# First transfers one behind the other, and the first attention scores in other PSUM banks

### What does this kernel compute?

```python
x = x + hybrid_mixer(rms_norm(x, g_mix), ...)      # one input projection, 1024 -> 6 x 512 columns
x = x + memory_cross_attention(rms_norm(x, g_xattn), rms_norm(mem, g_mem), ...)
x = x + conv_ffn(rms_norm(x, g_ffn), ...)
return rms_norm(x, g_final)

# hybrid_mixer:
q, k, v, gate_b, gate_c, x_in = split(h @ w_in)
# 8 heads x 64: three dilated causal windows (128,1), (512,4), (2048,16), a bias by distance on the
# logits, the three outputs merged by their softmax denominators
attn = num / den
conv = gate_b * causal_dwconv(gate_c * x_in, w_short_conv)
mixed = concat([rms_norm(attn, g_attn_out), rms_norm(conv, g_conv_out)])
return mixed @ w_out
```

### Which lines change?

Five things change:

- POOL issues the load of V's weights, waits until it has landed, issues K's, scales its share of block 0, waits until K's have landed, and issues Q's. B, C and X follow behind the scaling of blocks 2, 3 and 4 (before: Q, B, C, X behind blocks 2, 3, 4 and 5).
- SyncE waits until x of block 0 has landed ahead of issuing block 1's.
- In context blocks the sums of squares of the next block, and all that hangs on them, stand behind the first two value groups instead of behind all (two or three) of them.
- The attention's scores and outputs use other banks: the score banks are those whose pairs the last B, C and X groups of the projection don't use.
- The exponential of `xtab`, and the wait for its load, stands ahead of batch 8 instead of ahead of batch 0.

Nine small buffers also move by 64 bytes.

```diff
--- before.py
+++ after.py
@@ -101,13 +101,13 @@
     w_in3 = [v3(sb(f"w_in{g}", 85504 + 8192 * g, 8 * 512, BF16), 8) for g in range(6)]
     xs = [sb(f"xs{i}", 134656 + 12672 * i, 8 * MAXN) for i in range(2)]
     hN = [sb(f"hN{i}", (160000, 167424)[i], 8 * MAXN, BF16) for i in range(2)]
-    vst = [sb(f"vst{i}", off, 512, BF16) for i, off in enumerate((166336, 173760, 174784, 199296, 200320, 201344, 202368, 203392))]
-    c_sb = sb("c_sb", 175808, MAXN)
-    ub = v3(sb("ub", 177408, 4 * 400), 4)
-    t1 = sb("t1", 183808, MAXN)
-    rstd1 = sb("rstd1", 185408, MAXN)
-    wm3 = [v3(sb(f"wm{i}", 187008 + 4096 * i, 8 * 256, BF16), 8) for i in range(2)]
-    memn = sb("memn", 195200, 8 * 256, BF16)
+    vst = [sb(f"vst{i}", off, 512, BF16) for i, off in enumerate((166336, 173760, 174784, 199360, 200384, 201408, 202432, 203456))]
+    c_sb = sb("c_sb", 175872, MAXN)
+    ub = v3(sb("ub", 177472, 4 * 400), 4)
+    t1 = sb("t1", 183872, MAXN)
+    rstd1 = sb("rstd1", 185472, MAXN)
+    wm3 = [v3(sb(f"wm{i}", 187072 + 4096 * i, 8 * 256, BF16), 8) for i in range(2)]
+    memn = sb("memn", 195264, 8 * 256, BF16)
     memn3 = v3(memn, 8)
 
     V4 = v3(sb("V4", 85504, 22 * 512, BF16), 176)
@@ -236,7 +236,7 @@
         vs = [("V", t_) for t_ in tiles_of(j)]
         ks = [("K", oc) for oc in range(4)]
         if kind == "c":
-            return [("sq", j + 1)] + vs + [("st", j + 1), ("ln", j + 1), ("h", j + 1)] + ks
+            return [("sq", j + 1)] + vs[0:2] + [("st", j + 1), ("ln", j + 1), ("h", j + 1)] + vs[2:] + ks
         qs = [("Q", oc) for oc in range(4)]
         gs = [(what, oc) for oc in range(4) for what in "BCX"]
         if i == 0:
@@ -279,6 +279,9 @@
 
         return len(range(i, 14, NVST))
 
+
+    S_BANK = [b for b in range(8) if b // 2 not in {bank_no[NB - 1, what, 3] // 2 for what in "BCX"}][0:4]
+    O_BANK = [b for b in range(8) if b not in S_BANK]
 
 
     def v_tile(d, r, m0):
@@ -497,18 +500,18 @@
             pe.wait_ge(s_ea1, n_ev["act"])
             pe.wait_ge(s_ed1, n_ev["dve"])
             for h in range(2):
-                take(2 * (n % 2) + h)
+                take(S_BANK[2 * (n % 2) + h])
             for ui, us in enumerate(bt["units"]):
                 for u in us:
                     k0 = u["r"] + u["d"] * u["m0"]
                     for h in range(2):
                         rows = slice(64 * h, 64 * h + 64)
-                        m = t.matmul(bank(2 * (n % 2) + h, u["n"], 256 * ui + u["col"]),
+                        m = t.matmul(bank(S_BANK[2 * (n % 2) + h], u["n"], 256 * ui + u["col"]),
                                      lhsT=kT3[rows, bt["hp"], cols(k0, u["d"], 128)],
                                      rhs=queries(bt, u)[rows], start=True, stop=True)
             m.then_inc(s_qk, 1)
             for h in range(2):
-                free[2 * (n % 2) + h] = (s_e, n + 1)
+                free[S_BANK[2 * (n % 2) + h]] = (s_e, n + 1)
 
         def out_cols(bt, o, u):
 
@@ -520,7 +523,7 @@
 
         def av(n):
             bt = batches[n]
-            b0 = 4 + 2 * (bt["grp"] % 2)
+            b0 = O_BANK[2 * (bt["grp"] % 2)]
             if bt["first"]:
                 take(b0)
                 take(b0 + 1)
@@ -787,9 +790,6 @@
                         table(k)
                 elif what in ("V", "K", "Q", "M") and ev_no[j, what, k][0] == "act":
                     evac(j, what, k)
-        act.wait_ge(d_xtab, 16)
-        a.activation(out=xtab, in_=xtab, func=AF.Exp).then_inc(s_T, 1)
-
 
         def recip_of(hp, k):
             den = acc3[hp % 2][:, 1, :]
@@ -811,7 +811,10 @@
                     act.wait_ge(s_av, n - 3)
                 if n == 0:
                     act.wait_ge(s_pg1, N_PG)
-                b0 = 2 * (n % 2)
+                b0 = S_BANK[2 * (n % 2)]
+                if n == 8:
+                    act.wait_ge(d_xtab, 16)
+                    a.activation(out=xtab, in_=xtab, func=AF.Exp).then_inc(s_T, 1)
                 if bt["kind"] == "x":
                     a.activation(out=v3(e_sb[n % 4][:, 0:20], 2), in_=v3(psall[:, b0 * 512:b0 * 512 + 1024], 2)[:, :, 0:10],
                                  func=AF.Exp, scale=0.125).then_inc(s_e, 1)
@@ -1044,7 +1047,7 @@
             bt = [b_ for b_ in batches if b_["grp"] == gr][-1]
             acc = acc3[bt["hp"] % 2]
             dve.wait_ge(s_av, batches.index(bt) + 1)
-            b0 = 4 + 2 * (gr % 2)
+            b0 = O_BANK[2 * (gr % 2)]
             src = v3(psall[:, b0 * 512:b0 * 512 + 1024], 2)
             if bt["hp"] >= 2:
                 dve.wait_ge(s_attn, 4 * (bt["hp"] - 1))
@@ -1248,14 +1251,17 @@
 
         m_no = sorted((pg_no[key], key[2]) for key in pg_no if key[1] == "M")
         load_w(G_V)
+        pool.wait_ge(d_win[G_V], 16)
         load_w(G_K)
         h_of(0)
+        pool.wait_ge(d_win[G_K], 16)
+        load_w(G_Q)
         for j in range(NB):
             for what, k in orders[j]:
                 if what == "h":
                     h_of(k)
-                    if k in (2, 3, 4, 5):
-                        load_w((G_Q, G_B, G_C, G_X)[k - 2])
+                    if k in (2, 3, 4):
+                        load_w((G_B, G_C, G_X)[k - 2])
                     if k == "m":
                         load_m(0)
                         load_m(1)
@@ -1326,6 +1332,7 @@
 
         load_x(0)
         sy.dma_start(out=vecs, in_=vecs_d[:, :]).then_inc(d_vecs, 16)
+        sp.wait_ge(d_x[0], 16)
         load_x(1)
         load_x(2)
         for j in range(NB):
```

### What does the profiler show before the change?

How to read it: one execution, slowest core, us unless ns; L and a number is a source line. 1 busy time by engine, 2 the same in 40 slices (tenths; PEclk the granted TensorE clock), 3 DMA queues, 4 the chain that set the end, 5 groups by cost and what they waited for, 6 DMA issues and landing times.

```text
span 1191.5 us, 21414 instructions; the slowest of 8 cores (1172.3 to 1191.5 us)
## 1 busy us (share of the span) xinstructions
PE 1072.6 (90%) x7732; PEld 617.8 (52%) x7744; DVE 690.7 (58%) x1146; ACT 558.0 (47%) x843; POOL 227.6 (19%) x217
## 2 busy tenths in 40 slices
PE   0786999999788887989999999999999999799996
PEld 0443566668566653545555554444444444455553
DVE  1443434443688886664465777777777777312233
ACT  1433333333688876444565365555555555112111
POOL 1332221110032220000000023333333333200000
PEclk9998999999889977999999999999999999899999
DMA  8498742315400049702000003222222210901113
GB/s 169 129 196 182 192 85 55 61 28 138 164 3 2 2 82 212 202 1 54 1 1 1 1 1 54 36 36 36 37 36 36 37 31 9 176 17 58 57 57 113
DMA packets 52454, 83.10 MB, mean 70 GB/s; under 512 B 2176, under 2 KB 44288, under 8 KB 51968
## 3 DMA queue, kind: packets, MB, share of 16 engines
q0 software_dynamic: 22288, 35.68, 19.0%
q1 hardware_dynamic: 30064, 46.06, 12.5%
HBM read 104.82 MB, written 12.58 MB: 99 GB/s over the span
## 4 chain that ended last, share of the span: by engine, by line
PE 57%; ACT 14%; issue 10%; DVE 9%; POOL 5%; DMA 5%; ACTq 0%; DVEq 0%; POOLq 0%; SPq 0%
PE psall L424 38%; PE psall L700 13%; POOL act L1307 5%; PE psall L545 3%; ACT tv L946 3%; ACT tg L946 3%; DVE tv L1197 3%; PE psall L506 3%; DMA w_in<-w_in 2%; ACT e_sb L819 2%; DVE tg L1193 2%; ACT tg L934 2%; DMA xs<-xT 2%; DVE hN L982 1%; ACT acc L800 1%
## 5 line engine op out<-in xcount | busy, mean ns | idle before, releaser
L424 PE MATMUL psall<-hf,wup 128*128 128x412 bf16 (+1 forms) x1760 | 323.5, 336 | 12.4 <-DVE tg L1197 2.7
L424 PEld LDWEIGHTS psall<-hf,wup 128*128 128x128 bf16 x1760 | 164.2, 97 | 171.4 <-issue 49.0
L1307 POOL TENSOR_TENSOR act<-tg,tv 128x410 bf16<-128x410 f32 (+1 forms) x110 | 116.0, 1054 | 347.9 <-ACT tg L934 347.8
L424 PE MATMUL psall<-hN,w_in 128*128 128x384 bf16 (+3 forms) x1152 | 170.8, 309 | 2.4 <-DMA w_in<-w_in 2.4
L700 PE MATMUL psall<-act,wdn 128*128 128x410 bf16 (+1 forms) x880 | 160.6, 338 | 6.3 <-DVE tg L1197 6.3
L946 ACT ACTIVATE tg<-psall,vecs 128x410 f32<-128x410 f32 (+1 forms) x110 | 76.1, 692 | 151.0 <-POOL act L1307 144.7
L424 PEld LDWEIGHTS psall<-hN,w_in 128*128 128x128 bf16 x1152 | 112.9, 98 | 57.5 <-issue 3.2
L700 PEld LDWEIGHTS psall<-act,wdn 128*128 128x128 bf16 x880 | 86.0, 98 | 75.6 <-issue 8.3
L1193 DVE SCALAR_TENSOR_TENSOR tg<-psall,vecs,tg 128x410 f32<-128x410 f32 (+1 forms) x110 | 70.9, 645 | 79.7 <-ACT tg L946 79.7
L819 ACT ACTIVATE e_sb<-psall 128x1024 bf16<-128x1024 f32 x96 | 94.7, 1021 | 15.2 <-PE psall L506 13.9
L982 DVE SCALAR_TENSOR_TENSOR hN<-xs,vecs,rstd 128x384 bf16<-128x384 f32 (+2 forms) x72 | 51.2, 776 | 83.7 <-ACT rstd L719 83.7
(11 more groups left out here) (122 smaller groups left out, 1319.1 us busy)
## 6 DMA issues: line engine op xcount, KB each, us to landing
wup<-w_up POOLq DMA_DIRECT2D x22, 512.0 KB, 5.1
xs<-xT SPq DMA_DIRECT2D x7, 1536.0 KB, 11.7
yT<-xres SPq DMA_DIRECT2D x16, 410.0 KB, 3.3
w_in<-w_in POOLq DMA_DIRECT2D x6, 1024.0 KB, 17.0
wdn<-w_down POOLq DMA_DIRECT2D x8, 704.0 KB, 13.9
xres<-xT SPq DMA_DIRECT2D x3, 1640.0 KB, 45.6
xs<-xT SPq DMA_DIRECT2D x4, 1024.0 KB, 10.9
V<-vscr SPq DMA_DIRECT2D x2, 2048.0 KB, 12.3
```

The costliest lines, as they stand in the source:

```text
L424: m = t.matmul(out, lhsT=lhsT, rhs=rhs, start=i == 0, stop=i == len(pairs) - 1)
L1307: g.tensor_tensor(out=act_of(j, q)[:, 0:n], in0=tg[i % 2][:, 0:n], in1=tv[i % 2][:, 0:n], op=ALU.mult).then_inc(s_ab, 1)
```

### How long did it take before?

| | |
|---|---|
| median of 3 runs (lowest to highest) | 1192.21 us (1189.64 to 1193.2) |
| the profiled execution, its span (slowest core) | 1193.06 us, 1191.5 us |
| spans of the 8 cores | 1172.3 to 1191.5 us |
| PE, DVE, ACT, POOL busy | 1072.6, 690.7, 558.0, 227.6 us |
| mean granted clock of TensorE, by core | 0.965 to 0.974 |
| mean DMA engine busy in the first four slices of 29.8 us | 0.8, 0.4, 0.9, 0.8 |
| GB/s in these slices | 169, 129, 196, 182 |
| `w_in` loads: 6 of 1024 KB written, median from issue to landing | 17.0 us |
| `xs` loads: 7 of 1536 KB, 4 of 1024 KB, median from issue to landing | 11.7, 10.9 us |
| last matmul of the projection ends, attention's first scores begin | 305.9 us |

### What was expected?

The prediction took PE to bound the kernel, with gains only where PE waits: 6 (start) + 6 (context blocks) + 4.5 (attention) = 16.5 us off 1192.2, so 1176 us, 1167 to 1186 for 8 in 10.

### Faster or slower?

Faster: a run takes 0.93% less time than it did.

| | before | after |
|---|---|---|
| median, lowest to highest | 1190.93 us (1189.49 to 1193.2), 4 runs | 1180.65 us (1177.14 to 1181.8), 4 runs |
| ratio, 95% interval | | 0.9907 (0.9878 to 0.9936) |
| span of the slowest core, of all 8 | 1191.5 us, 1172.3 to 1191.5 | 1180.3 us, 1167.4 to 1180.3 |
| mean granted clock, by core | 0.965 to 0.974 | 0.969 to 0.972 |
| DMA engines busy, GB/s, first four slices | 0.8 0.4 0.9 0.8; 169 129 196 182 | 0.8 0.9 0.9 0.6; 154 192 183 195 |

The kernel is 0.93% faster, 10.3 us by the medians and 11 by the ratio; the forecast was 16.5 us.

What follows compares the result with a forecast made beforehand.

Steps and rivals of the forecast that it cites:

- The attention: Between projection and attention: ACT waits 6.47 us for the small table, DVE 4.73 us for ACT; about 4.5 us won.
- The start: First loads: V's weights at about 18 us, K's at 33, block 1 begins at about 39 instead of 45.20; 6 us won.
- the step that the prediction mis-sized: Start: POOL's new waits put its share of the scaling behind each landing, some 4 to 5 us.
- The context blocks: One value group behind the sums covers PE's idle time, x's landing wait shrinks; 6 us counted of 13 for two terms.
- Four such blocks: Context blocks of three value groups: covering most of the 1.85 us idle in each is worth up to 7 us.
- the last part no longer lies beside that load: First own block: weights start earlier, so their last part avoids the load of x, which holds PE for 5.86 us.
- shorter blocks run into the landings of x: Context blocks: the reason to count only 6 us of the two terms' 13 us.
- Denser work: Other side: it lowers the granted clock and, with late K's weights, gives 1197 us; slower by over 0.3% had 0.03.
- The rest only shifts: After the attention's start: the PE-bound remainder keeps its length, all 16.5 us being won ahead of it.

### Why was the prediction right in direction and too large?

**The main cause.** The kernel became 0.93% faster (1190.93 to 1180.65 us; ratio 0.9907, 0.9878 to 0.9936) from two parts of about equal size. About half is the start of the attention: with that part alone the kernel took 0.9960 of before, 4.8 us, and the time between the first scores and the first use of the values fell from 9.7 us on the mean of the cores to 5.15. The rest is the loads and the order of the sums together, 0.9964 with both and the attention as before, 4.3 us; by themselves they did nothing that could be measured, 0.9993 (0.9975 to 1.0010) for the loads and 1.0004 (0.9984 to 1.0023) for the order. The times inside the kernel that follow are means of the 8 cores of one profiled execution each. "Before" is then the mean of the three profiled kernels with the old loads and the old order, whose first scores lie 3.8 us apart (294.5 to 298.2), and "after" the mean of the two with both changed; the blocks are counted from 0.

**The attention, forecast 4.5 us.** The argument was that ACT's wait for the small table (6.47 us) lets DVE idle for 4.73 us, and that DVE can't start sooner than the convolution's end. It held: between the first scores and the first use of the values the kernel after took 4.5 us less, and the kernel with this part alone was 4.8 us faster. The small table's later exponential alone gave 3.3 us, an interval that overlaps the 4.8. With the old banks the second scores still waited 3.88 us for the convolution, and the second table product came 1.34 us late; the new banks took that away.

**The start, forecast 6 us.** The loads came earlier, V's by less than forecast: on the slowest core V's weights had landed at 21.8 us (forecast 18; 17.6 to 23.3 over the cores), K's at 34.2 (33). Block 1 began 3.7 us earlier on that core and 2.7 on the mean (42.1 to 39.5), not 6. What set its start is the step that the prediction mis-sized. It took POOL's waits to put the scaling behind each landing, 4 to 5 us, with block 1 at 39 all the same. The cost fell at V's landing: POOL scaled block 0 only then, V's weights lay ready from 21.8 to 26.20 us, and the sums for block 1, which stand behind those value groups, pushed block 1's scaling on DVE to 35.2 to 41.1 us, later than K's groups needed it. From the first value group to block 1 it is 14.5 to 14.8 us on the mean, before, after and with either part alone, so block 1 won only what the value groups had won: they began 2.5 us earlier (27.4 to 24.9). That K's groups began 4.8 us earlier (37.1 to 32.3) became idle time, 3.57 us ahead of block 1 on the slowest core. With POOL scaling ahead of its waits this idle time was gone, but x of block 2 then went out earlier, K's weights landed later (K's groups at 35.1 instead of 31.9 us) and K's 32 matmuls took 5.5 us instead of 3.7, and the kernel stayed at 0.9913 of before, where the whole change has 0.9907. In the first 60 us the DMA engines are busy nearly throughout (0.9 in the second slice, 0.4 before), so a load that goes out earlier can make another one late; that x of block 2 is what delayed K's weights fits the order of events and was not tried by itself. This fits the Trainium skill, DMA: Bandwidth & Descriptors, Issuing engines are not separate DMA queues: transfers issued by different engines run on the same 16 DMA engines and interleave.

**The context blocks, forecast 6 us of a possible 13.** The prediction took one value group behind the sums to be worth 1.7 us in four blocks, up to 7 us, and PE's wait of 5.86 us for the first own block's x to go with the earlier weights. "Four such blocks" was wrong in the count: block 4 has next to no idle time, since its successor is short (its length went from 11.50 to 11.25 us). Three blocks win 1.7 us each, 5.0 together. The 5.86 us were those of the slowest core; on the mean of the cores of that execution the wait was 2.1 us, and 1.1 over the three profiles, so there was little to win. Nor did "the last part no longer lies beside that load" come true: before, C's and X's weights were issued at 82.24 and 94.54 us and the load of x at 85.49; after, X's were issued at 83.18 and x at 86.42, so one part lies beside it instead of two. That shorter blocks run into the landings of x was right, and stronger than thought: with the order alone the wait for the first own block's x grew to 4.4 us on the mean, with a load of 16.5 us instead of 12.8, and 0.9 us were left at that block's start. With the weights a block earlier that load takes 13.7 us and the wait is 1.8 us, which is how the order needs the loads. That the whole is more than the sum, 4.3 us against 0.4, is only just outside what the intervals allow. What was kept between block 1 and the first own block is 1.6 us (4.3 us at the first own block, less the 2.7 at block 1); the slow matmuls of the next paragraph took 1.6 us of the rest, and another part went on the two cores of the kernel after that waited 6.52 and 7.24 us for x of block 4: on the slowest one that load was issued at 54.70 us and landed at 74.08, with B's and C's weights issued at 51.44 and 63.49 us beside it.

**What no term of the sum had: the lower clock.** Denser work was feared to lower the clock. What the rows show is slow matmuls behind longer idle times. Ahead of block 1 PE idled at most 1.4 us before and the value groups ran at 222 ns a matmul; after the change it idled 3.2 to 4.1 us on seven cores, and they ran at 307 to 409 ns, 331 in the median. On the eighth it idled 2.6 us and they ran at 226. In block 1 this cost 1.6 us (13.3 us long instead of 11.75), and in the first own block 1.2 us more (36.0 us instead of 34.8), behind an idle time of 3.94 us or more on all eight cores. That is 2.7 us of the 12 forecast for both stages. It was not new everywhere: before, the 32 matmuls of K's groups in block 0 took 5.2 to 6.4 us on 11 of 24 cores (the granted clock was 0.68 over the 5.27 us of one of them), behind 2.6 us of idle time or more, and 3.65 on the others (one of them behind 3.15 us); after, they took 3.65 or 3.66 on all, with at most 1.8 us ahead. That 0.8 us on the mean lies within what block 1 won. No kernel was run with the idle time changed and all else the same, so that the idle time is the cause is argued from these rows. The Trainium skill, TensorE: Matmul & The Clock Gate, What's actually happening, has the array at 1.2 GHz after idle time and at 2.4 GHz while busy; the granted clock of 0.67 over block 1's groups agrees.

**The rest only shifts.** That was right: from the first use of the values to the end, 874 us in both. The sum, then: 4.5 us where 4.5 was forecast, and 3.3 to the first scores (296.2 to 292.9 us) where 12 was. By whole kernels it is 4.8 and 4.3 us. That the measured 1180.65 us lies within the stated 1167 to 1186 is owed to the width of the range and to the attention's term; the other two terms were twice to four times too large.

**What stays open.** Which of the three load changes (the chained weights, the earlier B, C and X, block 1's x held back) keeps the first own block's x on time was not tried separately. Nor was it tried why the loads alone lose what they win: block 1 began 3.1 us earlier with them, block 1 and the first own block were 3.0 us longer with slow matmuls, and the second own block began 0.6 us earlier.

### What carries over to other kernels?

Two changes that do nothing measurable alone can be worth having together: a shorter block needs its loads earlier. So look for the wait that ends last once the first is gone, and try the parts both alone and together. A wait for a DMA on an engine that also computes holds that computation too; read from the trace what comes behind it in the same program order, and what its end in turn releases. Read a wait on all cores before you put it into a sum: 5.86 us on the slowest core were 2.1 on the mean. An idle time of PE of 3.2 us or more was in these runs mostly paid twice, once as the wait and once as 60 to 190 ns more on each matmul of 512 columns behind it; waits of 1 to 2 us were paid once.

### What did the runs show of the hardware?

- The same 16 value matmuls took 3.61 us (226 ns each) at a granted clock of 1.00 and 5.30 us (331 ns each) at 0.67 over the stretch; at block 1 of the kernel after the one core with 2.6 us of idle time ahead had the fast ones, the seven with 3.2 us or more the slow ones. Over all eight profiles, the 42 cores with 0 to 2.6 us ahead of block 1 had 222 to 227 ns a matmul, and of the 22 with 2.69 to 4.06 us all but two had 279 to 409. The length alone does not decide it: with the loads alone changed, 2.69 us of idle time ahead of block 1 were followed by 289 ns and 3.35 us by 222 ns on another core, and ahead of the first own block before, 3.49 and 3.50 us were followed by 222 and 340 ns; with POOL scaling ahead of its waits, 3.94 us on one core by 222. None of the idle times of 1.6 to 2.2 us between context blocks was followed by slow matmuls.
- The very first 16 value matmuls, those of block 0, took 5.95 us before and 6.15 us after (372 and 384 ns each, slowest cores), while the granted clock over them is shown as 1.00. So there the shown clock does not account for the time, and these runs don't say what does.
- The load of the first own block's x, 1584 KB, took 10.6 to 19.4 us from issue to landing, by what was in flight beside it and by core; cores of one execution differed by up to 15 us in when their first own block began (101.95 to 116.68 us before). In the executions before and after, the core that was last there was the last to end; with the attention part alone it was not (core 5 was last there, core 6 ended last).
